# First 1024 tokens by slices of the contraction, cache loads spread out, and a last quarter tile normed on two other engines

**Profiler page.** How to read it: one execution, slowest core, us unless ns; L and a number is a source line. 1 busy time by engine, 2 the same in 40 slices (tenths; PEclk the granted TensorE clock), 3 DMA queues, 4 the chain that set the end, 5 groups by cost and what they waited for, 6 DMA issues and landing times.

```text
span 1809.7 us, 28421 instructions; the slowest of 8 cores (1800.6 to 1809.7 us)
## 1 busy us (share of the span) xinstructions
PE 1768.1 (98%) x9856; PEld 915.0 (51%) x9856; DVE 720.4 (40%) x1856; ACT 393.5 (22%) x1056; POOL 208.8 (12%) x274
## 2 busy tenths in 40 slices
PE   6999979999999999999999999999999999999997
PEld 2466635544554554555444444456666655544443
DVE  0000356777777776444112112122222222245766
ACT  0111224443434433111111111111111111004321
POOL 3000000111111111100000000000000000005433
PEclk9999989999999999999999999999999999999999
DMA  9940643444544445822444444446333333567733
GB/s 149 170 76 1 85 58 59 76 64 66 71 71 70 68 73 76 152 36 36 81 70 70 72 84 83 77 82 114 66 63 66 62 65 69 120 149 208 223 129 116
DMA packets 125032, 159.49 MB, mean 88 GB/s; under 512 B 78880, under 2 KB 96800, under 8 KB 121888
## 3 DMA queue, kind: packets, MB, share of 16 engines
q0 software_dynamic: 39392, 97.34, 33.3%
q1 hardware_dynamic: 85504, 60.35, 14.4%
HBM read 218.66 MB, written 22.42 MB: 133 GB/s over the span
## 4 chain that ended last, share of the span: by engine, by line
PE 96%; DMA 3%; DVE 0%; issue 0%; POOL 0%; DVEq 0%; ACT 0%; ACTq 0%; SPq 0%; POOLq 0%
PE ps L448 26%; PE ps L437 26%; PE ps L353 14%; PE ps L456 13%; PE ps L476 13%; PE ps L363 2%; DMA SCR<-SCR 2%; PE ps L410 1%; DMA RING<-w 1%; PE ps L380 1%; PE ps L325 1%; POOL XT L775 0%; DVE RING L747 0%; PE ps L395 0%; PE ps L389 0%
## 5 line engine op out<-in xcount | busy, mean ns | idle before, releaser
L437 PE MATMUL ps<-XT,RING 128*128 128x512 bf16 (+2 forms) x2560 | 484.4, 348 | 0.0
L448 PE MATMUL ps<-XT,RING 128*128 128x512 bf16 (+2 forms) x2560 | 483.7, 347 | 0.0
L448 PEld LDWEIGHTS ps<-XT,RING 128*128 128x128 bf16 x2560 | 250.5, 98 | 220.1
L437 PEld LDWEIGHTS ps<-XT,RING 128*128 128x128 bf16 x2560 | 244.9, 98 | 221.6 <-issue 15.2
L710 DVE SCALAR_TENSOR_TENSOR SCR<-SCR,ps 128x512 f32<-128x512 f32 (+2 forms) x80 | 48.6, 608 | 482.1 <-PE ps L456 482.1
L353 PE MATMUL ps<-XT,RING 128*128 128x512 bf16 (+2 forms) x768 | 147.4, 355 | 18.7 <-DMA RING<-w 12.4
L507 ACT ACTIVATE SCR<-SCR,nm 128x257 f32<-128x257 f32 (+1 forms) x272 | 133.9, 494 | 124.8 <-DVE nm L630 117.2
L771 POOL DMA_DIRECT2D RING<-w x112 | 59.7, 541 | 724.4 <-PE ps L448 511.7
L556 ACT ACTIVATE SCR<-ps 128x512 f32<-128x512 f32 (+2 forms) x80 | 42.7, 534 | 425.9 <-PE ps L448 425.9
L456 PE MATMUL ps<-YC,RING 128*128 128x512 bf16 (+2 forms) x640 | 130.7, 347 | 0.0
L456 PE MATMUL ps<-QA,RING 128*128 128x512 bf16 (+2 forms) x640 | 130.7, 347 | 0.0
(11 more groups left out here) (132 smaller groups left out, 1308.8 us busy)
## 6 DMA issues: line engine op xcount, KB each, us to landing
RING<-w POOLq DMA_DIRECT2D x112, 512.0 KB, 5.5
y<-RING SPq DMA_DIRECT2D x16, 1024.0 KB, 4.4
RING<-w POOLq DMA_DIRECT2D x112, 128.0 KB, 3.1
XT<-x SPq DMA_DIRECT2D x18, 512.0 KB, 5.7
XT<-xt POOLq DMA_DIRECT2D x8, 512.0 KB, 23.2
YC<-w POOLq DMA_DIRECT2D x8, 512.0 KB, 43.3
YC<-x SPq DMA_DIRECT2D x16, 256.0 KB, 6.5
QA<-x SPq DMA_DIRECT2D x16, 256.0 KB, 6.3
```

Source lines behind the costliest of these rows:

```text
L437: ins = e.matmul(bank(b)[:, 0:w], lhsT=slot(i)[:, kc, :], rhs=xcut(n)[:, kc, :], start=kc == 0, stop=kc == 15)
L448: ins = e.matmul(bank(b)[:, 0:w], lhsT=slot(i)[:, kc, :], rhs=xcut(n)[:, kc, :], start=kc == 0, stop=kc == 15)
```

**Timings so far.**

- time, median of 3 runs: 1811.13 us (1811.02 to 1813.18)
- the profiled execution: 1811.48 us
- its span on the slowest core (core 3): 1809.7 us
- spans of the 8 cores: 1800.6 to 1809.7 us
- TensorE busy with matmuls: 1768.1 us, 98% of the span
- VectorE / ScalarE / GpSimd busy: 720.4 / 393.5 / 208.8 us
- HBM read / written: 218.66 / 22.42 MB
- chain of waits, by engine: TensorE 96%, DMA 3%

**Computes.**

```python
proj = jnp.einsum('bld,de->ble', x, w_in)
gb, gc, h, z_c, q, k, v, z_a, gate_c, gate_a = jnp.split(proj, SPLIT_OFFSETS, axis=-1)
conv_out, conv_state = short_conv(gc * h, conv_prev, conv_w)
y_c = jax.nn.silu(z_c) * gb * conv_out
o, k_state, v_state = attend_fn(q, k, v)      # window 128, sinks, ALiBi; decode: with caches
y_a = jax.nn.silu(z_a) * o
merged = (jax.nn.sigmoid(gate_c) * jnp.einsum('blc,cd->bld', y_c, w_conv_out)
          + jax.nn.sigmoid(gate_a) * jnp.einsum('bla,ad->bld', y_a, w_attn_out))
out = jnp.einsum('bld,de->ble', merged, w_out)
y = layer_norm(ALPHA * x + out, ln_g, ln_b)
```

**Patch.** Three things change.

1. The k and q blocks 0 and 1 get a second copy in HBM, `w0`, arranged by rows of the contraction. For each of the 16 steps, one slice of x (512 tokens) and one slice of `w0` (four blocks of 128 columns) are loaded, and TensorE then does four matmuls, one for each product, into four banks. `w0` takes ring slots 0 to 3, and the v weights move to the place where q blocks 0 and 1 stood. The second cut is done the same way, with x in eight pieces.
2. The caches are loaded in eight pieces, each ahead of a quarter of a weight block, and paced by the convolution's products; ring blocks 8 to 11 are loaded by paced quarters too. The units of the decode tokens (tile 16) come after those of tile 1 in the list, and not after those of tile 0.
3. The last column quarter of the last tile is normed by ScalarE, then multiplied and shifted by GpSimd. VectorE keeps the other three.

```diff
-UNITS = [(0, j, rp) for j in range(2) for rp in range(2)] + [(16, j, sp) for j in range(2) for sp in range(2)] + \
-        [(t, j, rp) for t in range(1, 16) for j in range(2) for rp in range(2)]
+UNITS = [(t, j, rp) for t in (0, 1, 16, *range(2, 16)) for j in range(2) for rp in range(2)]
-GROUP = [("k", 0, 1), ("k", 1, 1), ("q", 0, 1), ("q", 1, 1)]
+GROUP = [[("k", 0, n), ("k", 1, n), ("q", 0, n), ("q", 1, n)] for n in range(2)]
-    w += [("k", 0, 0), ("k", 1, 0), ("q", 0, 0), ("q", 1, 0), ("group",)] + GROUP
+    for n in range(2):
+        w += [("group", n)] + GROUP[n]
...
+        w0 = RING[:, 0:4, :].rearrange("p s e -> p (s e)").rearrange("p (k b j) -> p k b j", k=16, b=4)
+        wv_ = YC[:, 0:2 * 2048].rearrange("p (b e) -> p b e", b=2)
...
-        RINGLOADS = [(0, p_k, ORD[("k", 0, NCUT - 1)]), (1, p_k, ORD[("k", 1, NCUT - 1)]), (2, p_v, 17), (3, p_v, 17)]
+        RINGLOADS = [(None, p_q, ORD[("q", 1, NCUT - 1)])] * 4
-        QUARTERED = range(12, 40)
+        QUARTERED = range(8, 40)
...
-                    for quarter in range(4):
-                        e.wait_ge(d_xq[1][quarter], 16)
-                        for gi, b in zip(GROUP, gb):
-                            wv = slot(gi[1]) if gi[0] == "k" else wq[:, gi[1]]
-                            for kc in range(4 * quarter, 4 * quarter + 4):
-                                ins = e.matmul(bank(b), lhsT=wv[:, kc, :], rhs=xcut(1)[:, kc, :], start=kc == 0, stop=kc == 15)
-                            if quarter == 3:
+                    for kc in range(16):
+                        if n == 0:
+                            e.wait_ge(d_f[kc], 32)
+                        elif kc % 2 == 0:
+                            e.wait_ge(d_x1[kc // 2], 16)
+                        for i, (gi, b) in enumerate(zip(GROUP[n], gb)):
+                            ins = e.matmul(bank(b), lhsT=w0[:, kc, i, :], rhs=xcut(n)[:, kc, :], start=kc == 0, stop=kc == 15)
+                            if kc == 15:
                                 ins.then_inc(p_k if gi[0] == "k" else p_q, 1)
...
                     if t == 16:
+                        e.wait_ge(d_y[0], 16 * 8)
+                        e.activation(out=yt[0][:, 1536:2048], in_=pre(16, 3), func=AF.Identity, scale=rs[:, 16:17], bias=nmr[:, 16:17]).then_inc(a_la, 1)
                         continue
...
                     q = it[1]
+                    if q == 3:
+                        continue
-                    if q < 3:
+                    if q < 2:
                         first(q + 1)
...
-            x_quarter(0, 0)
-            ring_load(0)
-            for q in range(1, 4):
-                x_quarter(0, q)
-            ring_load(1)
-            q_load(0)
-            q_load(1)
-            for q in range(4):
-                x_quarter(1, q)
-            for b_ in range(2, 8):
-                q_load(b_)
-            ring_load(2)
-            ring_load(3)
+            for kc in range(16):
+                e.dma_start(out=XT[:, 512 * kc:512 * kc + 512], in_=xt_d[:, 512 * kc:512 * kc + 512]).then_inc(d_f[kc], 16)
+                e.dma_start(out=w0[:, kc], in_=w0_d[:, 512 * kc:512 * kc + 512].rearrange("p (b j) -> p b j", b=4)).then_inc(d_f[kc], 16)
+            for k in range(8):
+                lo = 16 * CUTS[1][0] + 1024 * k
+                e.dma_start(out=XT[:, lo:lo + 1024], in_=xt_d[:, lo:lo + 1024]).then_inc(d_x1[k], 16)
+            for b_ in range(2, 8):
                 e.dma_start(out=YC[:, b_ * 2048:(b_ + 1) * 2048], in_=w_d[4 + b_]).then_inc(d_q[b_], 16)
+            for i in range(2):
+                e.dma_start(out=wv_[:, i, :], in_=w_d[2 + i]).then_inc(d_wv, 16)
...
             e.wait_ge(p_q, 8 * NCUT)
             e.wait_ge(d_ko, 16)
-            e.dma_start(out=YC[:, 4352:8448], in_=ckt_d[:, :]).then_inc(d_cache, 16)
-            e.dma_start(out=vc, in_=cv_d.rearrange("b s e -> s b e")).then_inc(d_cache, 16)
-            for i in range(8, 12):
-                ring_load(i)
-            for q in range(28 * 4):
-                i, quarter = 12 + q // 4, q % 4
+            for q in range(32 * 4):
+                i, quarter = 8 + q // 4, q % 4
                 if quarter == 0:
                     _, s, val = RINGLOADS[i - NRING]
                     e.wait_ge(s, val)
-                e.wait_ge(p_c, 20 * (q // 16 + 1) + (q % 16) * 20 // 16)
+                if q > 0:
+                    e.wait_ge(p_c, 20 * (q // 16) + (q % 16) * 20 // 16)
+                if q < 8:
+                    if q < 4:
+                        e.dma_start(out=YC[:, 4352 + 1024 * q:5376 + 1024 * q], in_=ckt_d[:, 1024 * q:1024 * q + 1024]).then_inc(d_cache, 16)
+                    else:
+                        e.dma_start(out=vc[:, 4 * q - 16:4 * q - 12, :], in_=cv_d[4 * q - 16:4 * q - 12].rearrange("b s e -> s b e")).then_inc(d_cache, 16)
...
+            yq = yt[0][:, 1536:2048]
+            e.wait_ge(a_la, 3 * 16 + 1)
+            e.tensor_tensor(out=yq.rearrange("p (k e) -> p k e", k=2), in0=yq.rearrange("p (k e) -> p k e", k=2), in1=gvec[:, 6:8, :],
+                            op=ALU.mult).then_inc(g_l1, 1)
+            e.wait_ge(g_l1, 1)
+            e.tensor_tensor(out=yq, in0=yq, in1=bvec[:, 1536:2048], op=ALU.add).then_inc(g_lb, 1)
...
-            for q in range(4):
-                e.wait_ge(v_l2, q + 1)
+            for q in (0, 1, 3, 2):
+                if q == 3:
+                    e.wait_ge(g_lb, 17)
+                else:
+                    e.wait_ge(v_l2, q + 1)
                 e.dma_start(out=y_d[2048:2176, q * 512:(q + 1) * 512], in_=yt[0][:, q * 512:(q + 1) * 512]).then_inc(d_y[0], 16)
```

More of the change, by code:

```diff
@@ L109, in build_nc @@
     w_d = din("w", [100, 128, 16 * 128])
+    w0_d = din("w0", [128, 16 * 512])
     wo_d = din("wo", [4, 128, 16 * 512])
@@ L173, in Pn @@
         def Pn(u):
-            odd = YC[:, 15232:16256] if UN[u] < 8 else TABS[:, :]
+            odd = YC[:, 15232:16256] if UN[u] < 12 else TABS[:, :]
             return (odd if UN[u] % 2 else SCR[:, 2080:2592].bitcast(BF16)).rearrange("p (i s) -> p i s", i=4)
@@ L235, in build_nc @@
         d_qs = sem("d_qs"); d_const = sem("d_const"); d_tab = sem("d_tab")
-        d_xq = [[sem("d_xq%d_%d" % (n, q)) for q in range(4)] for n in range(2)]
+        d_f = [sem("d_f%d" % k) for k in range(16)]
+        d_x1 = [sem("d_x1_%d" % k) for k in range(8)]
+        d_wv = sem("d_wv")
         d_x = {n: sem("d_x%d" % n) for n in range(2, NCUT)}
-        d_q = [sem("d_q%d" % i) for i in range(8)]
+        d_q = {i: sem("d_q%d" % i) for i in range(2, 8)}
         d_w = [sem("d_w%d" % i) for i in range(NRING)]
@@ L257, in build_nc @@
         v_ag = sem("v_ag"); v_nm = sem("v_nm"); a_ln = sem("a_ln"); a_rs = sem("a_rs"); a_nr = sem("a_nr"); a_la = sem("a_la")
-        v_lg = sem("v_lg"); g_lb = sem("g_lb"); v_l1 = sem("v_l1"); v_l2 = sem("v_l2")
-        RINGLOADS = [(0, p_k, ORD[("k", 0, NCUT - 1)]), (1, p_k, ORD[("k", 1, NCUT - 1)]), (2, p_v, 17), (3, p_v, 17)]
+        v_lg = sem("v_lg"); g_lb = sem("g_lb"); g_l1 = sem("g_l1"); v_l1 = sem("v_l1"); v_l2 = sem("v_l2")
+        RINGLOADS = [(None, p_q, ORD[("q", 1, NCUT - 1)])] * 4
         RINGLOADS += [(12 + 4 * c + part, p_c, ORD[("c", c, NCUT - 1, part)]) for c in range(8) for part in range(4)]
@@ L269, in build_nc @@
         R_CONV, R_Z, R_D, R_WO = 4, 36, (44, 92), 140
-        QUARTERED = range(12, 40)
+        QUARTERED = range(8, 40)
         def ring_ready(e, i):
-            e.wait_ge(d_w[i % NRING], 16 * sum(4 if k in QUARTERED else 1 for k in range(i % NRING, i + 1, NRING)))
+            e.wait_ge(d_w[i % NRING], 16 * sum(4 if k in QUARTERED else 1 for k in range(i % NRING, i + 1, NRING) if k >= 4))
         QV, q_cnt = {}, [0, 0]
@@ L309, in prog_pe @@
                 kind, o_ = it[0], ORD[it]
-                if it in GROUP:
+                if kind in ("k", "q") and it in GROUP[0] + GROUP[1]:
                     continue
                 if kind == "group":
+                    n = it[1]
                     gb = []
-                    for gi in GROUP:
+                    for gi in GROUP[n]:
                         if gi[0] == "k":
@@ L332, in prog_pe @@
                     if kind == "k":
-                        ring_ready(e, b_)
-                        wv = slot(b_)
+                        wv = w0[:, :, b_, :]
                         b = take(XB[it], (a_k, o_), *([(v_ko, b_ + 1)] if n == 4 else []))
@@ L337, in prog_pe @@
                     elif kind == "q":
-                        e.wait_ge(d_q[b_], 16)
-                        wv = wq[:, b_]
+                        if b_ >= 2:
+                            e.wait_ge(d_q[b_], 16)
+                            wv = wq[:, b_]
+                        else:
+                            wv = w0[:, :, 2 + b_, :]
                         k_, val = QV[it]
@@ L348, in prog_pe @@
                     for kc in range(16):
-                        if kind == "k" and n == 0 and kc % 4 == 0:
```

(32 more changed lines are left out.)

**Effect.** Run time stayed within half a per cent, down by 0.47%.

The changed kernel takes 1803.54 us (median of 4 runs, 1802.21 to 1804.15), the kernel before, beside it, 1812.16 us. The ratio is 0.9953 with a 95% interval of 0.9941 to 0.9964: 8.6 us faster, where 17 us had been forecast, and 1.5 us outside the range. The spans of the eight cores are now 1798.4 to 1800.7 us; before, they were spread from 1800.6 to 1809.7 us.

A forecast was written before the change was run, and what follows sets the result against it. The prediction took TensorE to bound the kernel nearly everywhere, so the change acts on its gaps: 1811.1 - 13 (middle) - 3 (start) - 1 (end) gives 1794 us, range 1789 to 1802 us.

The forecast's parts named there:

- the two other terms: Start of the kernel and its last tile: forecast as gains of 3 us and 1 us.
- The start: First 512 tokens: four products per arriving slice end the first group near 32, second near 46 us; 3 us won.
- they land near 31 us in either kernel: Start: the first 4.2 MB, at 157 to 169 GB/s after 100 in the first 10 us, land near 31 us.
- The forecast's limit: Start: the next weight block lands near 47 us at the old rate, so at most 5 us is won.
- A rival that the forecast named: Start: 32 small transfers at half rate, 4.2 MB landing near 57 us, about 1817 us; chance of slower 0.04.
- The end: Last tile: VectorE loses two of eight operations of 0.7 us, about 1 us won.
- at about the same time: Last tile: ScalarE and GpSimd finish about when VectorE's shorter chain does; part of the 1 us gain.
- The middle: Between projections and first attention units: without the load burst, nearly all of 12.1 plus 1.3 us returns, 13 us.

The follow-up runs named there:

- the middle alone: Paced caches, paced ring blocks 8 to 11 and moved decode units, against the kernel before, start and last tile unchanged: 1798.9 to 1800.4 us, ratio 0.9926.

**Why the prediction was half right.**

The main cause of the measured gain is the one forecast: the burst of cache and weight loads that held the first attention transposes back is gone. With the paced loads and the moved decode units alone the kernel took 1798.9 to 1800.4 us, 0.9926 of the time before (0.9908 to 0.9944), and the wait of 12.1 us of TensorE for the first transposed probabilities, with the slower matmuls behind it, vanished; the stretch around it took 13.8 us less on core 3, against 13 forecast. With only the decode units moved and the burst kept, a wait of 12.3 us stayed and the time was 1.0006 of before. On core 3 the transposes landed 27.8 and 18.1 us after their issue in the burst, and 5.2 and 4.8 us after it with paced loads.

The kernel as changed nevertheless won only 8.6 us, because the two other terms had the wrong sign.

The start was to win 3 us, by four products for each slice of x and weights as it arrives, and lost 2.2 us on core 3 and 1.7 us on the average of the eight cores. The step that failed is "they land near 31 us in either kernel", said of the first 4.2 MB: the sum took the rate of the old, longer transfers and noted only that the new slices are smaller. With sixteen slices of one contraction step the first 40 us moved 5.4 MB instead of 5.95 on core 3, and the last slice was there at 36.81 us. With four slices of four steps and nothing else changed, 5.8 MB moved, the last slice was there at 31.45 us, as forecast, and the kernel took 1798.5 us, some 5 us less. The forecast's limit, the next weights near 47 us, came too early as well: cores that waited for them had them at 52.3 to 53.9 us with sixteen slices and at 49.5 to 50.0 us with four. So the new start with four slices is worth some 2.4 us against the old one, near the 3 forecast, and the finer slicing turned that into a loss of 1.7. A rival that the forecast named, small transfers at half the rate and 20 us lost, had the right direction and the wrong size: in the first 40 us 6 to 9% fewer bytes moved on cores 0 to 3. That rate does not explain all of the 5.4 us between the last slices. By the GB/s of the windows, 4.9 MB had landed when the last of sixteen slices was complete (0.80 + 1.45 + 1.54 + 6.81 us x 0.162), and 4.5 MB when the last of four was (1.00 + 1.55 + 1.69 + 1.45 us x 0.161), though the slices themselves hold 4.2 MB. So more of the later transfers had arrived ahead of the last slice; at 162 GB/s the 0.4 MB between the two stand for some 2.6 us, an estimate. Whether the length of a row or the number of transfers (32 against 8) does it was not separated, since the experiment changed both.

A price of the clock at the start was not forecast. It exists: on core 2 the granted clock fell to 0.67 from 30 to 40 us, a mean of the two levels of 1.2 and 2.4 GHz, after TensorE had waited between slices, and 68 matmuls from the last slice on took 16.48 us there, against 14.84 us on core 3 of the run that kept TensorE busy. But with TensorE kept busy by matmuls that feed nothing the clock stayed at 1.00 and the time was no better, 0.9955 of before: on five cores the next products then stood waiting for their own weights until 54.1 to 57.4 us. So the loads, and not the clock, bound the start, as far as a test can tell whose added matmuls also take time.

The end was to win 1 us, since VectorE does six passes on the last tile instead of eight, and lost 1.8 us on core 3. The step that failed is that ScalarE and GpSimd would finish "at about the same time" as VectorE's shorter chain: each engine was costed as if the others stood still, and the stores behind them were taken as unchanged. GpSimd's two passes took 1.51 and 1.52 us, and VectorE's passes beside them 1.75 instead of 0.74 us, and 2.41 instead of 1.41 us for the last two. So VectorE's last pass ended 8.5 us after the last matmul instead of 7.8, and the stores took 4.0 us behind it instead of 2.9. Without GpSimd's passes (the quarter then only normed) VectorE's took 0.75 and 1.41 us and ended after 6.5 us, but the stores then took 3.8 to 4.8 us, so that even then the end, 10.2 to 11.3 us on the eight cores, was about as long as the 10.6 to 11.0 us before. With the quarter back on VectorE the last stretch took 10.5 to 11.2 us on cores 0 to 3 instead of 12.4 to 12.5. Why the stores took longer stays open. The Trainium skill, "SBUF — State Buffer", section "Who interferes with whom", says that a VectorE instruction with two inputs in SBUF contends with a GpSimd instruction that reads SBUF; the passes here are of that kind, and the trace agrees (1.75 us beside GpSimd's pass, 0.75 us without it).

The middle's worth also depends on the core. Core 0 had waited only 3.3 us for transposes before and won 4.1 us in that stretch; the time is that of the slowest core, so the forecast from the core with the long wait was the right one for the time, up to the point where all cores are equal.

**What to carry to other kernels.**

A load that is not needed for tens of microseconds can still be the bottleneck if it goes out in one piece ahead of small transfers that are; pace it by the work that consumes time anyway, and look at the small transfers' time from issue to landing. When a wait for a large first load is cut into slices, take the rate of the smaller slices from a trace and not that of the large ones, and try coarser cuts too: four slices won where sixteen lost. Before moving elementwise work from VectorE to GpSimd at a kernel's end, count what GpSimd's passes add to VectorE's own, and the stores that come last.

**What the runs showed of the hardware.**

- In the kernel before, the long waits for the first transposes fell on every second core: 8.6 to 12.1 us on cores 1, 3, 5 and 7, and 1.6 to 3.3 us on the others. With only the units' order changed, the long waits (8.5 to 12.3 us) fell on cores 0, 2, 4, 5 and 7. So which core loses is not fixed by its number. Why some lose and others do not is not shown.
- The stretch from the last q block to the last matmul takes 1598.3 us on cores 0 and 3 in the whole change and with the middle alone, to 0.1 us; start and end are where the runs differ from each other.
